# Splitting the eviction of turned stick-breaking weights between ScalarE and VectorE

## The edit

The one copy of both heads is split: ScalarE copies bank AT (first head), VectorE copies bank AT+1 (second head) with a semaphore of its own. VectorE's copy of step t stands ahead of the weights of step t + 1 in its list. TensorE waits for both semaphores.

```diff
-        s_be = sem("pair_turned_in_sbuf")
+        s_be = sem("first_head_turned_in_sbuf")
+        s_be1 = sem("second_head_turned_in_sbuf")
...
             # pair_turn(t)
                 if t:
                     pe.wait_ge(s_be, t)
+                    pe.wait_ge(s_be1, t)
...
             # pair_values(t)
                 pe.wait_ge(s_be, t + 1)
+                pe.wait_ge(s_be1, t + 1)
...
             # ScalarE, pair_turned(t)
-                nc.scalar.copy(ab[:, t % 2, :, 0:n], bank(AT, 2).rearrange("p (e n) -> p e n", e=2)[:, :, 0:n]).then_inc(s_be, 1)
+                nc.scalar.copy(ab[:, t % 2, 0, 0:n], bank(AT)[:, 0:n]).then_inc(s_be, 1)
...
+            def pair_turned(t):
+                _, _, _, n = psteps[t]
+                dve.wait_ge(s_bt, t + 1)
+                if t >= 2:
+                    dve.wait_ge(s_bv, t - 1)
+                nc.vector.tensor_copy(ab[:, t % 2, 1, 0:n], bank(AT + 1)[:, 0:n]).then_inc(s_be1, 1)
...
                 if r == 0 and m % 4 == 1 and m > 1:
                     sample_place(m // 4 - 1)
+                pair_turned(t)
                 if t + 1 < NP:
                     pair_weights(t + 1)
                 if r == 1:
```

## What the kernel has to compute

```python
def sb_block(q, qpos, k, v, kpos, sb_bias):
    z = einsum('bqhd,bkhd->bhqk', q, k) * HEAD_DIM ** -0.5 + sb_bias
    causal = kpos < qpos
    log_1mb = where(causal, log_sigmoid(-z), 0.0)
    suffix = cumsum(log_1mb, reverse=True) - log_1mb
    a = where(causal, exp(log_sigmoid(z) + suffix), 0.0)
    return einsum('bhqk,bkhd->bqhd', a, v)
```

## Where the time went without the edit

| what | value |
|---|---|
| median of 3 runs (lowest, highest) | 2247.32 us (2245.49, 2252.7) |
| profiled execution, its time / its span | 2247.66 us / 2245.7 us |
| whole span: PE, VectorE, ScalarE busy | 93%, 41%, 27% |
| 833 to 1095 us (262 us, stick-breaking): PE, VectorE, ScalarE busy | 251.65, 206.57, 165.56 us |
| the same stretch: granted TensorE clock | 1.00 |
| the same stretch: ScalarE copy L1914 of 128x1024, x24, mean | 1.019 us |
| the same stretch: VectorE idle until the sigmoid L1906 / until the value products L1500 | 26.6 / 19.8 us |

### One profiled run, no edit

One profiled execution on the slowest core, in us unless ns is written; L12 is line 12 of the kernel. 1 busy time (PEld: TensorE's weight loads), 2 busy tenths in 40 slices (PEclk: granted clock), 3 DMA queues, 4 the chain that ended last, 5 costly groups with the idle time before them and its releaser, 6 DMA issues.

```text
span 2245.7 us, 32378 instructions
## 1 busy us (share of the span) xinstructions
PE 2094.5 (93%) x13864; PEld 1786.5 (80%) x13864; DVE 914.8 (41%) x1148; ACT 597.8 (27%) x953; POOL 101.2 (5%) x180
## 2 busy tenths in 40 slices
PE   6999999999987679999999997799999999999998
PEld 6999999999964556666667754498889998889996
DVE  6112011111215747877552315534443434444436
ACT  5311111111141146666310324421111111111113
POOL 3120001001020000000000000000000000000000
PEclk9999999999999889999999997999999999999999
DMA  6777774212186347777533031011111111111102
GB/s 206 246 262 252 243 255 136 58 49 60 38 316 233 118 163 245 246 257 252 190 118 117 19 112 57 1 48 38 57 38 57 38 38 38 50 45 57 38 19 80
DMA packets 146128, 274.59 MB, mean 122 GB/s; under 512 B 10921, under 2 KB 83394, under 8 KB 145218
## 3 DMA queue, kind: packets, MB, share of 16 engines
q1 hardware_dynamic: 129874, 181.50, 24.7%
q10 hardware_dynamic: 2656, 46.80, 6.2%
q0 software_dynamic: 13456, 44.23, 5.8%
HBM read 244.72 MB, written 73.77 MB: 142 GB/s over the span
## 4 chain that ended last, share of the span: by engine, by line
PE 87%; DVE 5%; ACT 3%; DMA 2%; issue 2%; SPq 0%; PEldq 0%; ACTq 0%; PEld 0%; DVEq 0%
PE psum L1678 17%; PE psum L1011 13%; PE psum L1015 13%; PE psum L1013 13%; PE psum L992 5%; PE psum L1516 3%; PE psum L1468 2%; PE psum L1361 2%; PE psum L1434 1%; PE psum L1500 1%; PE psum L1362 1%; PE psum L1363 1%; PE psum L1572 1%; PE psum L1544 1%; PE psum L1061 1%
## 5 line engine op out<-in xcount | busy, mean ns | idle before, releaser
L1011 PE MATMUL psum<-h0H,w0H 128*128 128x368 f32 (+1 forms) x1080 | 239.6, 331 | 1.8 <-DVE w0L L2298 1.8
L1015 PE MATMUL psum<-h0H,w0L 128*128 128x368 f32 (+1 forms) x1080 | 238.0, 329 | 0.0
L1013 PE MATMUL psum<-h0L,w0H 128*128 128x368 f32 (+1 forms) x1080 | 237.6, 329 | 0.0
L2601 DVE TENSOR_TENSOR xt<-psum,xt 128x1024 f32<-128x1024 f32 x144 | 176.1, 1223 | 138.7 <-PE psum L1678 138.7
L1011 PEld LDWEIGHTS psum<-h0H,w0H 128*128 128x128 f32 x1080 | 185.1, 189 | 2.1 <-DVE w0L L2298 2.1
L1015 PEld LDWEIGHTS psum<-h0H,w0L 128*128 128x128 f32 x1080 | 186.4, 189 | 0.0
L1013 PEld LDWEIGHTS psum<-h0L,w0H 128*128 128x128 f32 x1080 | 186.1, 189 | 0.0
L1678 PE MATMUL psum<-wH,hidH 128*128 128x512 f32 (+1 forms) x576 | 177.9, 390 | 0.0
L1678 PE MATMUL psum<-wH,hidL 128*128 128x512 f32 (+1 forms) x576 | 177.8, 390 | 0.0
L1678 PE MATMUL psum<-wL,hidH 128*128 128x512 f32 (+1 forms) x576 | 177.4, 389 | 0.0
L2298 DVE TENSOR_TENSOR w0L<-RA,w0H 128x1024 fp32r<-128x1024 f32 x46 | 56.3, 1225 | 280.5 <-ACT w0H L1729 280.4
(11 more groups left out here) (300 smaller groups left out, 2875.0 us busy)
## 6 DMA issues: line engine op xcount, KB each, us to landing
RA<-in_cache_sb_k SPq DMA_DIRECT2D x128, 256.0 KB, 3.7
RA<-in_cache_sb_v SPq DMA_DIRECT2D x128, 256.0 KB, 4.0
RA<-in_w_in SPq DMA_DIRECT2D x46, 512.0 KB, 6.4
PA<-in_w_up SPq DMA_DIRECT2D x16, 1024.0 KB, 5.4
PA<-in_w_down SPq DMA_DIRECT2D x16, 1024.0 KB, 4.9
out<-in_cache_win_k ACTq DMA_DIRECT2D x8, 2040.0 KB, 9.4
out<-in_cache_win_v ACTq DMA_DIRECT2D x8, 2040.0 KB, 15.1
RA<-in_cache_win_k SPq DMA_DIRECT2D x26, 512.0 KB, 6.7
```

The costliest lines, as they stand in the source:

```text
L1011: pe.matmul(out, wh, rhs_high[:, k, a:b], start=(k == 0), stop=False)
L1013: pe.matmul(out, wh, rhs_low[:, k, a:b], start=False, stop=False)
L1015: last = pe.matmul(out, wl, rhs_high[:, k, a:b], start=False, stop=(k == len(high) - 1))
L2601: nc.vector.tensor_tensor(xt[0:n, t, :], psum[0:n, at:at + 1024], xt[0:n, t, :], ALU.add).then_inc(s_ev, 1)
```

## Forecast, written ahead of the run

TensorE bounds the stick-breaking stage, busy 251.65 of 262 us. Some 20 us of stalls, with about 5 us back from ScalarE, gave +15 us, shaded to +13 us: 2260 us, range 2245 to 2275 us.

## Measured

Run time went up by 2.1%.

The changed kernel takes 2295.35 us (median of 4 runs, 2291.34 to 2300.69) against 2249.65 us of the kernel before, run beside it: a ratio of 1.0206, 95% interval 1.0177 to 1.0235, or 45.7 us more. Every run of the changed kernel is slower than the slowest one before (2252.7 us), so the loss is clear of noise; whether it exceeds 2% the interval leaves open. PE stands for TensorE in what follows.

What follows compares the result with a forecast made beforehand.

Steps and rivals of the forecast that it cites:

- What could be won: TensorE's 12 waits for ScalarE's copy in stick-breaking: each may shrink 0.43 us, about 5 us in all, never over 9.5 us.
- The stalls of the turn: TensorE's turn waits for VectorE's late weights: five or six stalls of about 1 us per pair, some 20 us in four.
- the step that it worked out: A 512-key step: VectorE's copy plus 4.4 us of weights against TensorE's 3.7 us of other work, stall about 1.3 us.
- The first failing step: In stick-breaking, the only cost summed was TensorE's turn waiting for VectorE's weights, some 20 us in four pairs.
- The second: The net loss in stick-breaking, +15 us, was lowered to +13 us for waits that overlap.
- The sum: Over stick-breaking: some 20 us of turn stalls, about 5 us back from ScalarE, so +15 us, shaded to +13 us.
- The other side: TensorE's other work nearly always covers VectorE's chain, stalls under 3 us, most of 9.5 us won: 2241 us; faster 0.16.

## Afterwards

### Why the prediction was right on the side and wrong on the size

The main cause is one of order. VectorE works its list in order, and its new copy stands ahead of the next weights, so it can't begin these until PE (TensorE) has turned the last ones, that is, transposed them. Before, it was a step ahead. With that lead gone, PE's waits in the stage grew from 10.0 to 40.2 us, and its granted clock in the stage fell from 1.00 to 0.96. Moving VectorE's copy behind the next weights, one line, brought the time from 2295.35 back to 2246.84 us, the same as before (ratio 0.9992, interval 0.9982 to 1.0001). The kernel before, with only a wait for the turn put in that place and no copy moved, took 2276.77 us, 28.4 us more than without it.

The forecast had this mechanism. What failed is its sum of costs: it charged one wait for VectorE's lateness, that of the turn for the weights, put PE's waits for VectorE's other work and the loss of clock at nothing, and took 2 us off for overlap. The runs showed 10.8 us of such other waits and at least 9.5 us more for the same matmuls.

That VectorE doesn't let a ready instruction pass is to be seen at 861.41 us of the changed kernel: the copy of the second head starts there, although its turn, begun at 858.50 us, took 1.09 us and so was over at 859.59 us. The sample weights' multiplication (860.20 us) and the output copy (860.81 us), which started only after that, stood ahead of it in the list. The Trainium skill says the same ("PSUM — Partial Sum Buffer", section "Engine vs sequencer instructions": the queues of ScalarE, VectorE and GpSimd are strictly first in, first out), and the trace agrees.

Point by point:

- What could be won. The forecast gave 5 us back from the shorter ScalarE copy, 0.43 us in each of 12 waits. Measured: that wait fell from 9.5 to 4.4 us, 5.1 us. Right in its sum, by some luck: with the copy behind the weights, where little else delays PE, the twelve waits shrank by 0.21, 0.57 and 0.43 us, four times each (4.8 us in all), as only eight of them stood behind a copy of 1,024 columns and four of these ended altogether. In the changed kernel part of the fall needs no shorter copy: in the kernel before with only the wait added, ScalarE's copy as long as ever, it fell to 7.2 us.
- The stalls of the turn. The forecast compared VectorE's copy and weights with PE's other work from turn to turn, and summed 20 us in four pairs of heads. It put that at five or six stalls of about 1 us in the twelve steps of a pair. Measured: 25.0 us in 28 waits. Right in kind and nearly in size: for the step that it worked out, it said 1.3 us, and there PE waited 1.02 us in each pair. What it left out are the last two steps, where PE has no more cache pages to turn and which hold 2.44 and 3.24 us; the other 26 waits make 19.3 us.
- The first failing step: these stalls were its only cost. VectorE also copies finished output banks and makes the sample weights, and PE waits for both: 8.2 us for the output copy (4 times 2.04 us, as the copy stood behind the sample weights) and 2.6 us for the sample weights. The forecast came near: it saw that the new copy is late, by 1.4 us, where the sample weights stand ahead of it. It was (861.41 against 859.59 us), but the wait of 2.04 us there is for the output copy just ahead of it. With the output copy put ahead of the sample weights its 8.2 us were gone, but 5.0 us turned up at the two others; so this term is lateness of the whole list more than that of one instruction.
- The second: "shaded to +13 us for waits that overlap". Waits don't only cost their own length here. The granted clock of the stage fell from 1.00 to 0.96, and four groups of PE (page transposes 75.6 to 77.3 us, value products 42.3 to 45.6, turns 40.3 to 43.0, sample turns 9.7 to 11.5; two of the 288 matmuls of the turns fall just ahead of the stretch) took 9.5 us longer for the same work. With transposes of no use in the longest waits, the clock was 1.00 again and the kernel 13.9 us faster by medians (7.6 us between the profiled executions), at 18.4 us of added PE work. The correction should have gone up, not down.
- The sum. 30.2 us more of waits, of which the 5.1 us saved on ScalarE are already taken off, and 9.5 us of slower matmuls are 39.7 us, of 43.7 us between the two profiled executions (45.7 by medians). Of the remaining 4 us, 1.5 us are the scores for 384 keys (6.4 to 7.9 us); the others were not told apart. The forecast of 15 us had the turn's stalls and ScalarE's saving, but not the two other waits, not the loss of clock and not the last two steps.
- The other side: "PE's other work nearly always covers VectorE's chain". It fell: 28 of 48 turns waited. Even with the copy moved behind the weights, where PE's other work does cover VectorE nearly everywhere, the time was only level. Of the 4.8 us saved on ScalarE's waits, a new wait in the last steps took back 2.5 us, and the two groups of matmuls behind that wait ran at 1.94 and 1.67 us where the step before took 1.09 and 1.10 us, 1.4 us more. Whether the copy behind the weights wins without that wait was not run.

### What to carry to other kernels

Suppose that engine A makes operands for a busy engine B, and that a copy of B's result is put into A's in-order list ahead of the next operands. Two engines that overlapped then take turns: A waits for B before the copy, and B waits for A behind it. Put the copy behind the operands that B will ask for next. Before pricing such a change, list every instruction of A for which B waits, since all of them become late together. Where the busy engine is TensorE and nearly full, price its new waits at their own length and then at what they do to its granted clock: here 30.2 us of waits brought at least 9.5 us of slower matmuls.

### What the runs showed of the hardware

TensorE fell to its lower clock inside a dense stage, first behind waits of at most 2.04 us. Kernel after, at the first fall and at the same step of the next pair of heads, and then the first of these with the waits filled (start us, duration us):

```profile
897.59 1.97 PE L1488 MATMUL psum<-ident,RA 128*128 128x128 f32 x8 [1.79 <-DVE RA L2414]
899.49 1.78 PE L1503 MATMUL psum<-RA,RQ 128*64 128x128 f32 x16
...
976.16 1.09 PE L1488 MATMUL psum<-ident,RA 128*128 128x128 f32 x8 [1.79 <-DVE RA L2414]
```

```profile
897.11 1.47 PE L1480 MATMUL psum<-ident 128*128 128x128 f32 x12
899.07 1.09 PE L1492 MATMUL psum<-ident,RA 128*128 128x128 f32 x8 [0.49 <-DVE RA L2421]
900.10 1.10 PE L1507 MATMUL psum<-RA,RQ 128*64 128x128 f32 x16
```

Behind a wait of 1.79 us, eight transposes took 1.97 us instead of 1.09: the lower of the two levels, 1.2 in place of 2.4 GHz. Filled up to a wait of 0.49 us, they took 1.09 us. Not every wait did it: behind the same 1.79 us at 976.16 us the eight transposes took 1.09 us, and behind waits of 1.02 and 2.04 us, four value products at 861.64 us took 0.44 us, and behind the same two waits at 938.73 us they took 0.70 us. So one wait alone doesn't tell; what shows the cause is the stage as a whole, at 0.96 with the waits and at 1.00 with the longest of them filled. The Trainium skill ("TensorE: Matmul & The Clock Gate", section "What's actually happening") says that a gate sets the array's clock, at two levels, by how busy the engine has been of late; the traces agree.
